# Modulation rows of up to twelve weight tiles in one PSUM region, summed once, and w_mod tiles multiplied two at a time

**Profiler page.** The page is one execution under the profiler, slowest core; times in us unless marked ns, Lnnn a source line. Parts: engine busy times, 40 slices in busy tenths (PEclk is TensorE's granted clock), DMA queues, the critical chain, the costliest instruction groups (busy, mean ns, idle before and its releaser), DMA issues.

```text
span 740.5 us, 15516 instructions; the slowest of 8 cores (734.7 to 740.5 us)
## 1 busy us (share of the span) xinstructions
PE 683.5 (92%) x5410; PEld 655.0 (88%) x5410; DVE 388.5 (52%) x875; ACT 272.4 (37%) x590; POOL 26.1 (4%) x21
## 2 busy tenths in 40 slices
PE   2569998999999999999999999999899789899995
PEld 1469887899999999999999999999899789899995
DVE  0344766657656576647554631335434884564423
ACT  4332653333443343434433422124334554233212
POOL 0000000000000000000000000000016500000000
PEclk9777999999999999999999999999899989899998
DMA  8655231131122311221313594433266245576661
GB/s 229 229 190 210 86 115 41 46 115 58 58 87 86 115 58 58 86 87 58 105 67 114 164 334 158 156 130 115 85 187 213 86 171 183 163 235 215 193 238 30
DMA packets 27772, 99.13 MB, mean 134 GB/s; under 512 B 2992, under 2 KB 4656, under 8 KB 27568
## 3 DMA queue, kind: packets, MB, share of 16 engines
q1 hardware_dynamic: 27552, 95.50, 38.5%
q10 hardware_dynamic: 144, 2.63, 1.1%
HBM read 97.59 MB, written 0.52 MB: 133 GB/s over the span
## 4 chain that ended last, share of the span: by engine, by line
PE 77%; DVE 9%; issue 6%; ACT 4%; DMA 2%; SPq 1%; DVEq 1%; ACTq 0%
PE pp L1482 17%; PE pp L1484 16%; PE pp L1483 16%; PE pp L1492 11%; PE pS L1618 3%; PE pM L1520 2%; DMA xo<-xo_in 2%; PE pS L1604 2%; PE pS L1605 2%; PE pp L1629 1%; PE pp L1630 1%; PE pM L1531 1%; DVE kS L1085 1%; PE pp L1562 1%; DVE hf L1116 1%
## 5 line engine op out<-in xcount | busy, mean ns | idle before, releaser
L1482 PE MATMUL pp<-hS,ws 128*128 128x256 f32 (+2 forms) x768 | 242.3, 315 | 3.8 <-DVE hS L697 2.0
L1484 PE MATMUL pp<-hS,ws 128*128 128x256 f32 (+2 forms) x768 | 238.4, 310 | 0.0
L1483 PE MATMUL pp<-hS,ws 128*128 128x256 f32 (+2 forms) x768 | 237.9, 310 | 0.0
L1482 PEld LDWEIGHTS pp<-hS,ws 128*128 128x128 f32 x768 | 145.2, 189 | 9.6 <-issue 9.5
L1483 PEld LDWEIGHTS pp<-hS,ws 128*128 128x128 f32 x768 | 145.8, 190 | 0.1
L1484 PEld LDWEIGHTS pp<-hS,ws 128*128 128x128 f32 x768 | 145.5, 189 | 0.0
L811 ACT ACTIVATE ws<-raw 128x1024 fp32r<-128x1024 f32 x51 | 53.8, 1056 | 29.7 <-PE pp L1484 29.6
L1104 DVE TENSOR_TENSOR ws<-raw,ws 128x1024 fp32r<-128x1024 f32 x47 | 57.3, 1220 | 11.6 <-ACT ws L811 11.5
L970 ACT ACTIVATE tg<-pp 128x384 f32<-128x384 f32 (+2 forms) x48 | 18.4, 384 | 95.8 <-PE pp L1484 73.3
L1399 DVE TENSOR_TENSOR pt<-pS,pt 128x512 fp32r<-128x512 f32 (+1 forms) x56 | 31.4, 608 | 20.6 <-ACT pt L1027 20.5
L1482 PE MATMUL pp<-yS,ws 128*128 128x384 f32 (+1 forms) x128 | 40.5, 316 | 0.0
(11 more groups left out here) (198 smaller groups left out, 1101.6 us busy)
## 6 DMA issues: line engine op xcount, KB each, us to landing
raw<-wt SPq DMA_DIRECT2D x108, 512.0 KB, 4.1
mid<-wt SPq DMA_DIRECT2D x29, 512.0 KB, 4.4
more<-wt SPq DMA_DIRECT2D x29, 512.0 KB, 4.7
early<-wt SPq DMA_DIRECT2D x6, 512.0 KB, 5.7
xs<-xs_in SPq DMA_DIRECT2D x4, 642.0 KB, 9.3
x<-xs_in ACTq DMA_DIRECT2D x1, 2568.0 KB, 16.7
xo<-xo_in SPq DMA_DIRECT2D x4, 254.0 KB, 12.1
out<-h_own SPq DMA_DIRECT2D x2, 256.0 KB, 2.5
```

Of the source, the lines that this page charges most:

```text
L1482: pe.matmul(o, hi, a[:, 0, k, c], start=first, stop=False)
L1483: pe.matmul(o, hi, a[:, 1, k, c], start=False, stop=False)
L1484: last = pe.matmul(o, lo, a[:, 0, k, c], start=False, stop=end)
```

**Starting point.**

- time, median of 3 (lowest to highest): 741.58 us (741.48 to 742.57)
- profiled execution, slowest core: 740.5 us
- spans of the eight cores: 734.7 to 740.5 us
- TensorE matmul busy: 683.5 us, 92%
- VectorE busy: 388.5 us, 52%
- ScalarE busy: 272.4 us, 37%
- chain that ended last, share of TensorE: 77%
- moved by DMA: 99.13 MB, mean 134 GB/s

**Reference program.**

```python
for l in range(DEPTH):                       # DEPTH = 2, D_MODEL = 1024
    mod_x = silu(c) @ w_mod[l] + b_mod[l]        # w_mod[l]: (1024, 3072)
    shift_x, scale_x, gate_x = split(mod_x, 3)
    mod_c = silu(c_ctx) @ w_mod[l] + b_mod[l]
    shift_c, scale_c, gate_c = split(mod_c, 3)
    hx = rms_norm(x, norm_w[l]) * (1 + scale_x) + shift_x
    hc = rms_norm(ctx, norm_w[l]) * (1 + scale_c) + shift_c
    px, pc = hx @ w_in[l], hc @ w_in[l]
    ...                                      # short convolution, windowed attention, merge
    if l < DEPTH - 1:
        ctx = ctx + gate_c * out_c
    x = x + gate_x * out_x
return rms_norm(x, final_norm_w)
```

**Change tried.** Pairs become packs. The early ones still hold two tiles; behind them there is one of 8 tiles (the gates of layer 0) and two of 12 (layer 1). All tiles of a pack accumulate in the same 128 columns of the bank. Tile e takes a shifted view of the zero-padded `silu_p`, so that its two results land in rows 2e and 2e+1 of each group, and zeros are added to the others' rows. One copy of 128 columns and one matmul against a selector of 2 x (number of tiles) columns end a pack. `modulate` waits until two tiles are owed and then issues both.

```diff
-V_ALL = V_SEL + 2
+PACK = 12
+V_ALL = V_SEL + 2 * PACK
...
-                firsts = [(0, 2 * KT + 2 * i) for i in range(KT // 2)] + [(1, 2 * i) for i in range(3 * KT // 2)]
+                firsts = [(0, 2 * KT, KT), (1, 0, PACK), (1, PACK, PACK)]
...
             def modulate(n=1):
 
+                owed.append(n)
+                if sum(owed) < 2:
+                    return
+                n = sum(owed)
+                owed.clear()
                 for _ in range(n):
                     if not rows and firsts:
-                        at, i = firsts.pop(0)
-                        pair = self.pair(at, i, i + 1)
-                        rows.extend([("row", pair, 0), ("row", pair, 1)])
+                        at, i, size = firsts.pop(0)
+                        pair = self.pair(at, *range(i, i + size))
+                        rows.extend(("row", pair, e) for e in range(size))
                     if rows:
                         if len(due) and rows[0][2] == 0:
                             it.append(("modsum", due.pop(0)))
-                            if it[-1][1].n == KT + KT // 2 - 1:
+                            if it[-1][1].n == KT:
                                 it.append(("modv", 0, 2 * KT, 3 * KT))
-                                continue
                         it.append(rows.pop(0))
-                        if it[-1][2]:
+                        if it[-1][2] == len(it[-1][1].tiles) - 1:
                             due.append(it[-1][1])
...
-            return pS[:, 2 * BANK:2 * BANK + 2 * P] if pair.early() else pM[:, P:3 * P]
+            return pS[:, 2 * BANK:2 * BANK + P] if pair.early() else pM[:, P:2 * P]
+
+        def silu_at(k, e):
+
+            return silu_p[:, k, ROWS - 2 * (e + 1):2 * ROWS - 2 * (e + 1)]
...
-                    if e:
-                        act.wait_ge(row_done, pair.tiles[1].mod + 1)
+                    if e == len(pair.tiles) - 1:
+                        act.wait_ge(row_done, pair.tiles[-1].mod + 1)
                         wait(act, mod_done, pair.n)
                         act.activation(rows_s[:], rows_of(pair), ACT.Copy).then_inc(rows_kept, 1)
...
-                        last = pe.matmul(rows_of(pair)[g * ROWS:(g + 1) * ROWS, e * P:(e + 1) * P], silu_p[:, k, :],
-                                         raw_tile(t)[:, k * P:(k + 1) * P], start=(k < GROUPS),
-                                         stop=(k >= KT - GROUPS))
+                        last = pe.matmul(rows_of(pair)[g * ROWS:(g + 1) * ROWS], silu_at(k, e),
+                                         raw_tile(t)[:, k * P:(k + 1) * P], start=(e == 0 and k < GROUPS),
+                                         stop=(e == len(pair.tiles) - 1 and k >= KT - GROUPS))
...
-                    for e, t in enumerate(pair.tiles):
-                        at = 2 * (t.layer * 3 * KT + t.i)
-                        last = pe.matmul(pM[:, at:at + 2], rows_s[:, e * P:(e + 1) * P], vec[:, V_SEL:V_SEL + 2],
-                                         start=True, stop=True)
-                    last.then_inc(mod_done, 1)
+                    at, n = mod_col(pair.tiles[0]), 2 * len(pair.tiles)
+                    pe.matmul(pM[:, at:at + n], rows_s[:], vec[:, V_SEL:V_SEL + n],
+                              start=True, stop=True).then_inc(mod_done, 1)
...
-    return np.float32(np.arange(P)[:, None] % ROWS == np.arange(2)[None, :])
+    return np.float32(np.arange(P)[:, None] % ROWS == np.arange(2 * PACK)[None, :])
```

More of the change, by code:

```diff
@@ L109, in ws_before @@
         return None if self.u <= WS else self.u - WS - (self.u <= 2 * WS)
-class Pair:
+class Pack:
     def __init__(self, n, layer, tiles):
@@ L151, in new_tile, with pair @@
         return t
-    def pair(self, layer, a, b):
-        pair = Pair(len(self.pairs), layer, [self.new_tile("mod", layer, a), self.new_tile("mod", layer, b)])
+    def pair(self, layer, *which):
+        pair = Pack(len(self.pairs), layer, [self.new_tile("mod", layer, i) for i in which])
         self.pairs.append(pair)
@@ L196, in build @@
             if layer == 0:
-                firsts = [(0, 2 * KT + 2 * i) for i in range(KT // 2)] + [(1, 2 * i) for i in range(3 * KT // 2)]
+                firsts = [(0, 2 * KT, KT), (1, 0, PACK), (1, PACK, PACK)]
             else:
                 firsts = []
+            owed = []
             begun = []
@@ L340, in build @@
             if layer == 0:
-                modulate(2 * len(firsts) + len(rows))
+                modulate(sum(size for _, _, size in firsts) + len(rows))
         it.append(("final",))
@@ L354, in number @@
                 t.begins = t.ends = n
-                item[1].rows_after = len(self.mods_before)
+                if item[2] == 0:
+                    item[1].rows_after = len(self.mods_before)
             if item[0] == "modsum":
@@ L484, in build @@
         vec = sb("vec", [P, V_ALL])
-        silu_t, silu_p = sb("silu_t", [P, 2 * KT]), sb("silu_p", [P, KT, ROWS])
-        rows_s = sb("rows_s", [P, 2 * P])
+        silu_t, silu_p = sb("silu_t", [P, 2 * KT]), sb("silu_p", [P, KT, 2 * ROWS - 2])
+        rows_s = sb("rows_s", [P, P])
         modv, mod_a = sb("modv", [P, DEPTH, 3 * KT, 2]), sb("mod_a", [P, DEPTH, KT, 2])
@@ L646, in rows_of, with mod_col @@
         def rows_of(pair):
-            return pS[:, 2 * BANK:2 * BANK + 2 * P] if pair.early() else pM[:, P:3 * P]
+            return pS[:, 2 * BANK:2 * BANK + P] if pair.early() else pM[:, P:2 * P]
+        def silu_at(k, e):
+            return silu_p[:, k, ROWS - 2 * (e + 1):2 * ROWS - 2 * (e + 1)]
+        def mod_col(t):
+            if t.layer == 0 and t.i < 2 * KT:
+                return 4 * (t.i % KT) + 2 * (t.i // KT)
+            return 2 * (t.layer * 3 * KT + t.i)
         STATS = {0: 1, 1: 2, 2: 1}
@@ L1171, in _ @@
             dve.wait_ge(const_ready, 1)
-            dve.scalar_tensor_tensor(out=silu_p[:, :, 0:2].rearrange("p k s -> p s k"),
+            dve.scalar_tensor_tensor(out=silu_p[:, :, ROWS - 2:ROWS].rearrange("p k s -> p s k"),
                                      in0=silu_t[:].rearrange("p (s k) -> p s k", s=2), scalar=1.0,
@@ L1183, in _ @@
                     for t in (k, KT + k):
+                        col = 4 * k + 2 * (t // KT)
                         last = dve.scalar_tensor_tensor(
-                            out=modv[:, 0, t, :], in0=pM[:, 2 * t:2 * t + 2], scalar=0.5,
+                            out=modv[:, 0, t, :], in0=pM[:, col:col + 2], scalar=0.5,
                             in1=vec[:, V_BM + t:V_BM + t + 1].broadcast_to([P, 2]), op0=ALU.mult, op1=ALU.add)
```

**Predicted.** The prediction took TensorE to bound the kernel where the change acts. From 741.6 us it took 6 for late sums, 2.5 for joined rows and 1.2 for the opening, and added 0.5 for lost filler: 732.4 us, range 728 to 737.5.

**Effect.** The kernel now needs 1.5% less time.

The changed kernel took 730.17 us (median of 4, 729.52 to 730.79) beside 741.53 us for the kernel before on the same chip (median of 4, 740.62 to 742.57). The ratio is 0.9846, with a 95% interval from 0.9833 to 0.9859: 11.4 us, or 1.5%, faster. The slowest core's profiled span fell from 740.5 to 728.2 us.

A forecast was written before the change was run, and what follows sets the result against it.

The forecast's parts named there:

- Late sums: Behind the opening, most sum matmuls go: 4.6 to 7.6 us off TensorE's path, counted as 6 us.
- Joined rows: Row tiles two at a time save switches: some 0.2 us a pair, up to 3 us over 16, counted as 2.5.
- Lost filler: In attention, every second step loses a row tile that hid a wait for the transposes: 0.5 us cost.
- Opening: In the opening, one sum matmul instead of two and half the copy's columns: 0.2 us less for six pairs, 1.2 us.
- The feared way to the other side: Two w_mod tiles hold two of four landing buffers; TensorE waits 0.6 us at 16 joined places, more in attention: 743.5 us.

**Why the prediction was right, and which of its terms were not.**

**The cause.** The kernel became faster because TensorE, which bounds the time from 92 us to the last sum (busy for 471 of 480 us before) and stands in the chain of the opening, had less to do and left the projections less often. The total went from 741.53 to 730.17 us. By runs that put one part in or out, it splits into 4.3 us from the first sum to the first scores (4.2 with the opening changed alone), 4.9 us from the late sums, and 1.8 us net from joining the rows, with 0.6 us behind the last sum (seen on one core); that is 11.6 us for 11.4 timed. The measured time lies in the range that was forecast, 728 to 737.5 us around 732.4, but each of the four terms was off, and the errors partly made up for one another: that the total came within 2.3 us was in part luck.

**Late sums, 6 us forecast.** The prediction took the mean of two readings of 16 sums, 0.34 us each in the chain and 0.53 us each as busy time in the window. The chain's was the right one. With the changed opening and the joined rows, but still two matmuls for each of 16 late pairs, TensorE took 4.9 us longer between the first scores and the last sum than in the changed kernel; 16 x 0.34 us less three sums of 0.13 us is 5.0. With one matmul for each of 16 pairs the excess was 1.8 us for 13 sums, 0.14 us each. The busy time of the window also counts time in which neighbours run: before the change the four records of the sum at 483.05 us lasted 0.50 us, while the next row tile had begun at 483.48.

**Joined rows, 2.5 us forecast.** The mechanism was right: a lone tile adds 0.57 us and slows the projection matmul behind it from 0.17 to 0.37 us. The step that failed was the size, "some 0.2 us less" for a pair. Two tiles together take 1.01 us with one such switch, 1.21 us in all, against 1.54 us for two lone ones, so a pair saves 0.33 us and 16 save 5.3 us. With the rows one at a time again the changed kernel took 5.0 us more between the first scores and the last sum, and 5.6 us by the waits and the one tile that differ there as well. The Trainium skill, page TensorE: Matmul & The Clock Gate, Part 3, states that matmuls whose outputs start at different groups of 32 PSUM partitions run concurrently in the array. The trace agrees: sixteen records with a mean of some 280 ns add only 0.57 us. The 0.20 us on the first projection matmul is paid once behind each such block, lone or joined, and the change halves the number of blocks. Why it costs 0.20 us no run shows.

**Lost filler, 0.5 us forecast.** Here the prediction missed a wait. It looked for the cost in attention's waits for transposes and took it to be small; the new wait there is 0.9 us. It read over one line of the diff. The plan before had a `continue` behind the sum of layer 0's gates, which kept the next row tile away from it. Without it the first tile of layer 1 stands right behind that sum, and TensorE stops for 1.6 us until VectorE, which works on transposed probabilities first, has read the gates from the bank. With those rows moved one place on, the wait was gone, and the stretch from the first scores to the last sum was 1.2 to 1.4 us shorter. These waits (2.5 us, and 2.2 us with two matmuls for each of 16 late pairs) are the larger part of why joining is worth 5.3 us by its blocks, but only 1.8 us net behind the first scores when it is added to the changed opening. The prediction did not count a move either: one lone tile stood in front of the first scores, at 92.78 us, and the joined plan has all 32 behind them, 0.8 us more there. That leaves 5.3 - 2.2 - 0.8 = 2.3 us for 1.8 measured; the 0.5 us between them stays open.

**Opening, 1.2 us forecast.** This was the largest miss. With the opening changed alone the kernel took 747.20 us where the one before took 750.82 us on that chip, and the stretch from the first sum to the first scores fell from 86.0 to 81.8 us. The prediction counted 0.2 us for six pairs, from sums of 0.35 to 0.6 us. In the even part a pair does save 0.22 us. But the first sum took 1.00 us on seven of the eight cores, and it fell to 0.57 us, at a granted clock of 0.50 as at 1.00. ScalarE's copies fell from 0.37 to 0.26 us, and two pairs near 55 us took 11.56 instead of 13.52 us on core 0. Their sums account for under 0.8 us of that; the stretch at 1.2 GHz there shrank from 6.8 to 3.4 us, and by my estimate work that fills 3.4 us at half the clock takes 1.7 us at the full one. The prediction treated the opening as if it ran at one clock, though the profile gave a granted clock of 0.80 there. The Trainium skill, page TensorE: Matmul & The Clock Gate, Part 1, states that this clock gate grants half or all of the pulses and nothing between. The windows here agree: 0.50 inside the stretch and 1.00 outside, with values between only where a window of 2 us holds both.

**The feared way to the other side** was that two w_mod tiles at once would hold landing buffers and make TensorE wait at each of the 16 joined places. It did not come: from 90 to 560 us no wait of TensorE in the changed kernel ends on a DMA.

**What stays open.** Why the clock rose again earlier in the changed opening was not tried by itself; the engine was busy without pause from about 55 us in both kernels. That the opening's gain is part of this change, and not of the run, is shown by the run with the opening alone, which had the same 3.4 us at the low clock. The halved copy and the single matmul of an early pair were not tried apart. How the 4.3 us divide between the changed opening and the row tile that left that stretch is not resolved either: on core 0 the tile is 0.8 of 3.5 us, while the opening alone, with the tile still there, gave 4.2 us over all cores.

**What to carry to other kernels.**

Small matmuls between large ones are priced by what they add to the chain, not by their busy time: here 0.34 us for two, 0.12 us for one, and 0.20 us for each return from a block of packed 32-row tiles. Give several small results rows of their own in one PSUM region, so that one copy and one summing matmul end them all, and put such blocks side by side. When a batch changes the order of items, look at what now stands right behind each read of the same bank by another engine: an item between them saves most of the wait, here 1.2 to 1.4 of 1.6 us.

**What the hardware showed that was not expected.**

- With some 0.2 to 0.4 us less of sums for most pairs, in a chain that runs partly at 1.2 GHz, the time at 1.2 GHz near 55 us also fell, from 6.8 us on six cores and 10.2 us on two to 3.4 us on six and 6.8 us on two, and much the same with the opening changed alone.
- A sum matmul against 16 or 24 selector columns costs no more than against 2: mean 225 and 236 ns a record.
- The same kernel before had a median of 741.53, 750.82 and 775.75 us on three chips. The granted clock between the last scores and the last sum was 0.98 to 1.00 on the first, and 0.94 to 0.98 on most cores of the second, in the runs of the variants. Behind the last sum it was 0.95 to 0.96 on the first, 0.88 to 0.92 on the second, and 0.81 to 0.85 on the third, where that part took 180 to 191 us instead of 171 to 174. So parts worth under 0.5% are better read from stretches at equal clock than from ratios across chips.
